# Hybrid decoder trunk: the value copies of the first two recurrence units in their own step, and two PSUM banks exchanged at the recurrence's end

## The diff under test

In the first layer ScalarE copies the values of units 0 and 1 at the end of steps 0 and 1 instead of steps 1 and 2; from unit 2 on nothing is changed, and step 2 has no such copy. At the end of both recurrences the value product of the last unit goes to BA_ instead of BV_, the scores of the last two units to BV_ instead of BA_, and the output products 4 and 7 to BA_ instead of BV_. VectorE's addition of output product 3 moves from the end of its step to ahead of the masking of unit 31's scores. The arithmetic is the same.

```diff
--- before.py
+++ after.py
@@ -1142,13 +1142,19 @@
 
     BF_, BG_, BQ_, BV_, BA_, BK_, BO_, BT_ = range(8)
 
+    def hg_vb(k):
+        return BA_ if k == NU - 1 else BV_
+
+    def hg_ab(k):
+        return BV_ if k >= NU - 2 else BA_
+
     def hg_v_pe(pe, l, k):
         h, g = divmod(k, 4)
         wq = wtile(W["qv", l][h])
         pe.wait_ge(*landed(W["qv", l][h]))
-        pe.wait_ge(*hold(BV_, "hvtk", (l, k)))
+        pe.wait_ge(*hold(hg_vb(k), "hvtk", (l, k)))
         for c in range(4):
-            ins = acc(pe, ps[:, BV_, c * 128:(c + 1) * 128],
+            ins = acc(pe, ps[:, hg_vb(k), c * 128:(c + 1) * 128],
                       [(hT[:, kc, g * GS + c * 128:g * GS + (c + 1) * 128], wq[:, kc, 128:256]) for kc in range(8)])
         ins.then_inc(*up("pe_hV", (l, k)))
 
@@ -1167,12 +1173,13 @@
     def hg_AT_pe(pe, l, k):
         H = hg_H(k)
         kk, qe = H["kk"], H["qq"][:, 0, :]
-        pe.wait_ge(*hold(BA_, "ham", (l, k)))
+        ba = hg_ab(k)
+        pe.wait_ge(*hold(ba, "ham", (l, k)))
         pe.wait_ge(*at("hkk2", (l, k)))
         pe.wait_ge(*at("hqe", (l, k)))
         for c in range(4):
-            acc(pe, ps[:, BA_, c * 128:c * 128 + 64], [(kk[:, c, 0:128], qe[:, c * 128:c * 128 + 64])])
-            acc(pe, ps[:, BA_, c * 128 + 64:c * 128 + 128], [(kk[:, c, 64:192], qe[:, c * 128 + 64:c * 128 + 128])])
+            acc(pe, ps[:, ba, c * 128:c * 128 + 64], [(kk[:, c, 0:128], qe[:, c * 128:c * 128 + 64])])
+            acc(pe, ps[:, ba, c * 128 + 64:c * 128 + 128], [(kk[:, c, 64:192], qe[:, c * 128 + 64:c * 128 + 128])])
         pe.wait_ge(*hold(BT_, "hk2t", (l, k)))
         pbf = ps[:, BT_, 0:256].bitcast(BF16)
         for c in range(4):
@@ -1202,12 +1209,12 @@
         opm_pe(pe, l, 3, BG_)
         hg_SS_pe(pe, l, NU - 2)
         hg_AT_pe(pe, l, NU - 1)
-        opm_pe(pe, l, 4, BV_)
+        opm_pe(pe, l, 4, BA_)
         hg_KV_pe(pe, l, NU - 1)
         opm_pe(pe, l, 5, BF_)
         opm_pe(pe, l, 6, BG_)
         hg_o_pe(pe, l, NU - 1)
-        opm_pe(pe, l, 7, BV_)
+        opm_pe(pe, l, 7, BA_)
         hg_SS_pe(pe, l, NU - 1)
 
     def hg_pe(pe, l):
@@ -1271,6 +1278,11 @@
             ins = acc(pe, ps[:, BO_, c * 128:(c + 1) * 128],
                       [(H["vtk"][:, c, :], H["am"][:, c, :]), (H["sbf"][:, c, :], H["qq"][:, 1, c * 128:(c + 1) * 128])])
         ins.then_inc(*up("pe_hO", (l, k)))
+
+    def hg_v_act(act, l, k):
+        act.wait_ge(*at("pe_hV", (l, k)))
+        act.e.activation(hg_H(k)["vtk"], ps[:, hg_vb(k), :].rearrange("p (a b) -> p a b", a=4), AF.Copy,
+                         scale=-1.0).then_inc(*up("hvtk", (l, k)))
 
     def hg_act(act, l):
         for i in range(NU + 3):
@@ -1335,11 +1347,10 @@
                 else:
                     h = i // 4
                     act.e.activation(hg_LF(i), hg_LF(i), AF.Ln, bias=small[:, 8 + h:9 + h]).then_inc(*up("hL3", (l, i)))
-            if 0 <= i - 1 < NU:
-                k = i - 1
-                act.wait_ge(*at("pe_hV", (l, k)))
-                act.e.activation(hg_H(k)["vtk"], ps[:, BV_, :].rearrange("p (a b) -> p a b", a=4), AF.Copy,
-                                 scale=-1.0).then_inc(*up("hvtk", (l, k)))
+            if l == 0 and i < 2:
+                hg_v_act(act, l, i)
+            elif 0 <= i - 1 < NU and (l > 0 or i > 2):
+                hg_v_act(act, l, i - 1)
             if l > 0 and i == 0:
                 for n in range(2):
                     kv_values_act(act, l, n)
@@ -1381,12 +1392,12 @@
                     nm_h_dve(dve, l, 0, 3)
                     for n in range(2):
                         kv_keys_dve(dve, l, n)
-            if i >= NU and i < NU + 2:
-                opm_dve(dve, l, 2 * (i - NU))
+            for u in {NU: (0,), NU + 1: (2, 3)}.get(i, ()):
+                opm_dve(dve, l, u)
             if 0 <= i - 2 < NU:
                 k = i - 2
                 dve.wait_ge(*at("pe_hT", (l, k)))
-                dve.e.tensor_tensor(hg_H(k)["am"], ps[:, BA_, :].rearrange("p (a b) -> p a b", a=4),
+                dve.e.tensor_tensor(hg_H(k)["am"], ps[:, hg_ab(k), :].rearrange("p (a b) -> p a b", a=4),
                                     maskA[:, None, :].to_broadcast([128, 4, 128]), ALU.mult).then_inc(*up("ham", (l, k)))
             if 0 <= i - 2 < NU:
                 k = i - 2
@@ -1434,7 +1445,7 @@
                 kv_memn_dve(dve, 0, range(2 * (i - 6), 2 * (i - 6) + 2))
             if l == 0 and i in (12, 13):
                 kv_keys_dve(dve, 0, i - 12)
-            for u in {NU: (1,), NU + 1: (3, 4), NU + 2: (5, 6, 7)}.get(i, ()):
+            for u in {NU: (1,), NU + 1: (4,), NU + 2: (5, 6, 7)}.get(i, ()):
                 opm_dve(dve, l, u)
 
     def hg_pool(pool, l):
```

## What the kernel has to compute

```python
LAYER_KINDS = (0, 1, 2, 0)   # 0 = HGRN2, 1 = sliding-window attention, 2 = convolution
...
for layer in range(DEPTH):
    h = rms_norm(x, norm_mix_g[layer])
    ...
    proj = h @ a_w_in[idx]                              # q, f_raw, values, gate, xa queries
    mix = hgrn2_mixer(proj[..., :-XA_WIDTH], lb_all[layer], a_o_norm_g[idx])
    ...
    x = x + jnp.concatenate([mix, xa], axis=-1) @ w_out
    h2 = rms_norm(x, norm_mlp_g[layer])
    x = x + squared_relu_mlp(h2, mlp_w_up[layer], mlp_w_down[layer])

# hgrn2_chunked, one chunk of 64 tokens, S the state of a head
b = jnp.cumsum(gc, axis=2)
attn = jnp.einsum('bhik,bhijk,bhjk->bhij', qc, decay, kc)          # masked scores
o = (jnp.einsum('bhij,bhjv->bhiv', attn, vc)
     + jnp.einsum('bhik,bhkv->bhiv', qc * jnp.exp(b), S))
S = (jnp.exp(b_last[:, :, 0, :])[..., None] * S
     + jnp.einsum('bhjk,bhjv->bhkv', kc * jnp.exp(b_last - b), vc))
```

## The kernel as it stood

| | |
|---|---|
| median of 3 runs | 3740.48 us |
| lowest, highest | 3365.74, 3935.82 us |
| the profiled execution's own time | 3363.85 us |
| its span (slowest core), all cores | 3362.1 us, 3356.6 to 3362.1 us |
| PE busy | 3255.3 us (97%) |
| DVE, ACT, POOL busy | 46%, 53%, 26% |
| chain that ended last, PE's share | 89% |

### Its profile

One profiled execution on the slowest core, in us unless ns is written; L12 is line 12 of the kernel. 1 busy time (PEld: TensorE's weight loads), 2 busy tenths in 40 slices (PEclk: granted clock), 3 DMA queues, 4 the chain that ended last, 5 costly groups with the idle time before them and its releaser, 6 DMA issues.

```text
span 3362.1 us, 54496 instructions; the slowest of 8 cores (3356.6 to 3362.1 us)
## 1 busy us (share of the span) xinstructions
PE 3255.3 (97%) x18494; PEld 1603.4 (48%) x18818; DVE 1550.6 (46%) x2451; ACT 1766.2 (53%) x2749; POOL 883.5 (26%) x1036
## 2 busy tenths in 40 slices
PE   5999999999999999999999999999999999999999
PEld 2666444444454444444445444444456664444444
DVE  4778462113567553222165572221178884621122
ACT  4877463432567465422557765323558874624422
POOL 3888130000332121000120051000158880300000
PEclk9999999999999999999999999999999999999999
DMA  6342223333141124333254514233342221232333
GB/s 151 39 51 29 30 32 52 40 42 48 23 63 14 20 26 57 38 38 38 32 86 112 120 24 66 38 38 38 38 56 34 27 33 26 32 44 38 38 39 113
DMA packets 260938, 160.05 MB, mean 48 GB/s; under 512 B 6848, under 2 KB 249792, under 8 KB 260672
## 3 DMA queue, kind: packets, MB, share of 16 engines
q0 software_dynamic: 226928, 116.24, 28.0%
q1 hardware_dynamic: 33744, 40.31, 3.7%
HBM read 255.98 MB, written 16.78 MB: 81 GB/s over the span
## 4 chain that ended last, share of the span: by engine, by line
PE 89%; DVE 4%; issue 3%; ACT 2%; DMA 1%; another core or an unknown queue 0%; DVEq 0%; POOL 0%; ACTq 0%; SPq 0%; POOLq 0%
PE ps L440 85%; PE ps L546 1%; DVE scr L1405 1%; PE ps L1643 1%; PE ps L1650 1%; DVE hT L573 1%; DVE mixT L1424 0%; DVE scr L1412 0%; DMA xT<-x 0%; DVE scr L1429 0%; PE ps L1179 0%; DMA wslot<-wup 0%; PE ps L450 0%; ACT scr L791 0%; PE ps L2206 0%
## 5 line engine op out<-in xcount | busy, mean ns | idle before, releaser
L440 PE MATMUL ps<-hT,wslot 128*128 128x512 bf16 x6698 | 1515.4, 379 | 26.3 <-DVE xT L882 6.3
L440 PE MATMUL ps<-mixT,wslot 128*128 128x512 bf16 (+1 forms) x4456 | 1038.5, 378 | 10.9 <-DVE xT L882 4.4
L440 PEld LDWEIGHTS ps<-hT,wslot 128*128 128x128 bf16 x6880 | 666.2, 98 | 795.6 <-issue 27.3
L967 DVE TENSOR_TENSOR xT<-ps,xT 128x512 f32<-128x512 f32 x512 | 354.2, 692 | 1217.8 <-PE ps L440 1204.8
L948 ACT ACTIVATE scr<-ps 128x512 f32<-128x512 f32 x512 | 304.8, 595 | 869.9 <-PE ps L440 865.9
L440 PEld LDWEIGHTS ps<-mixT,wslot 128*128 128x128 bf16 x4544 | 442.8, 98 | 537.4 <-issue 14.6
L440 PE MATMUL ps<-scr,wslot 128*128 128x512 bf16 (+1 forms) x1097 | 270.4, 370 | 1.1
L427 POOL DMA_DIRECT2D wslot<-wdn x64 | 56.5, 883 | 788.6 <-PE ps L440 763.4
L950 ACT ACTIVATE mixT<-scr 128x512 bf16<-128x512 f32 x384 | 241.6, 629 | 36.2 <-ACT scr L948 1.1
L427 POOL DMA_DIRECT2D wslot<-wup x64 | 56.8, 888 | 642.7 <-PE ps L440 642.7
L440 PEld LDWEIGHTS ps<-scr,wslot 128*128 128x128 bf16 x1120 | 109.5, 98 | 122.3
(11 more groups left out here) (181 smaller groups left out, 3380.3 us busy)
## 6 DMA issues: line engine op xcount, KB each, us to landing
wslot<-wup POOLq DMA_DIRECT2D x64, 512.0 KB, 6.1
wslot<-wdn POOLq DMA_DIRECT2D x64, 512.0 KB, 5.6
wslot<-win POOLq DMA_DIRECT2D x53, 512.0 KB, 6.5
wslot<-wout POOLq DMA_DIRECT2D x23, 512.0 KB, 5.8
xT<-x SPq DMA_DIRECT2D x8, 1024.0 KB, 21.8
wslot<-wkv POOLq DMA_DIRECT2D x16, 512.0 KB, 7.0
y<-xT SPq DMA_DIRECT2D x6, 1024.0 KB, 4.2
ud<-scr SPq DMA_DIRECT2D x8, 512.0 KB, 6.5
```

The costliest lines, as they stand in the source:

```text
L440: ins = pe.e.matmul(out, a, b, start=i == 0, stop=i == len(pairs) - 1)
L967: dve.e.tensor_tensor(xT[:, o, gs(g)], ps[:, mlp_bank["dn", l, hp, o, g], :], xT[:, o, gs(g)], ALU.add).then_inc(*up("dnadd", (l, hp, o, g)))
```

## A guess before measuring

The prediction took TensorE, 97% busy, as the bound. Gains of 5 us at the start, 5.0 in layer 0 and 5.3 in layer 3, about 15 of 3363.85 us, gave 3349 us, range 3341 to 3361.

## Timing with the edit

The edit hardly moved the run time (-0.43%).

| | before | after |
|---|---|---|
| median of 8 runs | 3367.18 us | 3352.70 us |
| lowest | 3364.49 us | 3350.76 us |
| profiled execution | 3363.85 us | 3353.32 us |
| spans of the 8 cores | 3356.6 to 3362.1 us | 3345.1 to 3351.6 us |

The ratio is 0.9957, with a 95% interval of 0.9943 to 0.9972: 0.43% or 14.5 us less. Some executions of both kernels, among them the one that gave the median of 3740.48 us above, ran at a lower granted clock on one die and are left out of the ratio.

What follows compares the result with a forecast made beforehand.

Steps and rivals of the forecast that it cites:

- The last value product: Ends of layers 0 and 3: in the masked scores' bank it loses its wait, 2.7 and 3.0 us.
- The low clock: Last value product in layers 0 and 3: its half-clock run after the wait goes, gaining 1.3 us in each.
- The addition: Ends of layers 0 and 3: unit 3's addition ahead of the masking removes an output product's wait, 1.0 us each.
- The step that missed at the ends: Ends of layers 0 and 3: TensorE feeds the later steps itself, so these move up with it; no separate size.
- The start: First layer, value products of units 1 and 2: copy waits go, VectorE then paces TensorE; 5 us gained, 2 to 8.
- The rival: Start and ends: norm held back, low clock spreads, new waits replace old; about 3368 us; no chance of its own given.

## Afterwards

### Why the prediction was right, and where its terms were off

**What gained the time.** The change gains 14.5 us of 3367 (ratio 0.9957, interval 0.9943 to 0.9972) because TensorE, busy for 97% of the span, no longer stands waiting for a PSUM bank at three places. By stages of one profiled execution each, medians of 8 cores: 3.4 us at the start, 5.0 us at the end of the recurrence in layer 0, 4.3 us in layer 3, together 12.6 us. The mean of the eight spans fell by 12.7 us in the same two executions. The other 1.9 us of the 14.5 no run here puts down to a cause. The forecast was 3349 us within 3341 to 3361; it came to 3352.7. The forecast gain of about 15 us lies nearer to the 14.5 than its terms deserve: they added up to 15.3 us where the stages show 12.6, and that the whole came so close is in part luck.

**The last value product.** The forecast was that the last value product of the recurrence, put into the bank of the masked scores, which is free by then, loses its wait of 2.7 or 3.0 us for ScalarE's copy. It did: the last two value products stood 6.56 and 6.92 us apart before and 3.74 us after, and as much with the exchange of banks alone. In this kernel a bank with one role tied the product to the reader of the unit before, although another bank stood idle. The Trainium skill, page "PSUM — Partial Sum Buffer", section "PSUM bank collisions raise a hardware error", asks for PSUM to be guarded by semaphores per bank and quadrant, or more simply per bank; the kernel's `hold` does the latter, and no run here shows a collision.

**The low clock.** The forecast added 1.3 us in each layer for a value product at half clock. This holds only for some cores: before, 5 of 8 cores showed it in layer 0 and 4 of 8 in layer 3, after a wait of the same length. Over all three profiled kernels that kept this wait it was 34 of 48 cases (8 cores, two layers each), over the three with the banks exchanged none of 48. Where it occurred, the stretch to the cross-attention was 26.5 to 26.8 us instead of 25.19, so 1.3 to 1.6 us. On the cores that had it the whole gain at an end was 4.9 to 5.2 us, as the forecast has it; on those that did not, only 3.5 us in layer 0 and 3.6 in layer 3. That the median of layer 0 is the 5.0 us of the forecast is thus luck: more than half of the cores ran slow there in this one execution. A product of 32 matmuls of 128 columns took up to 3.57 us against 1.95, at the levels of 1.2 and 2.4 GHz; from the start of the product to that of the next row it was 3.36 us on one such slow core and 1.79 us on a fast one, or 105 and 56 ns for each matmul. The Trainium skill, page "TensorE: Matmul & The Clock Gate", section "Wait — 56ns, not 53.3ns?", gives 106.7 and 55.6 ns from start to start at that width; the trace agrees within 2%.

**The addition.** The forecast was 1.0 us in each layer from adding output product 3 ahead of the masking. With the exchange of banks alone the wait of 1.04 us stayed on all cores, and with the addition moved as well the stretch from the last value product to the cross-attention took another 1.21 and 1.20 us less. The wait was a matter of VectorE's order alone: output product 6 shares the bank of output product 3, which was added only behind the masking and state update of the last unit, 31.

**The step that missed at the ends.** The forecast said that TensorE feeds the later steps itself, so that these move up with it. The first output product (0) does not wait for TensorE alone: it reads the gated output of unit 28, which GpSimd writes. With TensorE earlier this became a new wait of 0.34 us in layer 0 and 0.60 us in layer 3. With the banks exchanged alone, the stretch from the last value product to the cross-attention was 25.70 and 25.96 us against 25.19 on a core of before at full clock: 0.5 and 0.8 us of the gain were given back, all but 0.2 of it in this wait.

**The start.** The forecast was that both waits for ScalarE's copy (5.81 and 4.85 us) go, that VectorE's writes of the normalised stream then pace TensorE, and that 5 us are gained, 2 to 8. Both waits went and VectorE took their place: on one core the waits for the copy fell from 10.7 us to nothing and those for VectorE's writes rose from 1.7 to 8.0 us. The gain in the stretch from the first unit's value product to the fourth's was 3.4 us, 3.1 with this part alone, so the term was too large by 1.6. It is uncertain by some 0.7: with the start left as it was and only the banks at the ends exchanged, the stretch took 51.0 us instead of 51.7. TensorE's idle time in the stretch fell by 4.6 us (14.6 to 10.0, medians), but its busy time rose by some 1.6 (36.7 to 38.2): the matmuls that VectorE's writes released ran in part at the low clock, and this cost more than the two value products gave back at full clock. That price the forecast named but set too low. The mechanism was shown by shortening 16 of VectorE's writes of the normalised stream to an eighth of their columns: in the changed kernel the stretch fell from 48.3 to 40.15 us, in the kernel before only from 51.7 to 47.8, since there the copy still stood late in ScalarE's list. So the move of the copies is worth 3.4 us with VectorE's full writes and 7.7 us with the short ones: a little over half of it was hidden behind the next limit. The clock goes with that limit: one core's granted clock between 50 and 70 us was 0.89 after the change and 1.00 with the short writes, and TensorE's busy time in the stretch fell from 38.2 to 33.7 us; with the full writes TensorE stood idle for some 0.3 us between single matmuls.

**The rival** in the forecast, 3368 us by a held-back norm or a new limit at the ends, did not come about. Of what it named, the new wait at the ends was there, though for GpSimd and only 0.34 and 0.60 us, and the low clock at the start was there too: TensorE's busy time of 38.2 us is 4.5 more than the 33.7 with the short writes, but before the change it had also been 3.0 more. Together they stayed well below the waits removed. The norm was not held back: on the fastest cores its scale for the next token group (L567) was begun 10.17 us after the first value product, before and after.

### What to carry to other kernels

When a wait of the busiest engine is removed, price what stands right behind it: here 10.7 us of waits were worth 3.4, because the next producer came only a little earlier than the old one and the matmuls it released one by one ran in part at the low clock. At the end of a software pipeline, look which fixed-role buffers have already fallen idle and lend one to the product that waits; then check the inputs that other engines deliver to the work that moves up. A low clock after a wait is a cost only on the cores that show it: read all cores before adding it to the sum.

### What was not expected of the hardware

After waits of the same length, 2.7 us in layer 0, the last value product ran at half clock on 5 cores (3.41 to 3.56 us) and at full clock on 3 (1.95 us), in one execution. In layer 3 four cores showed 2.78 to 3.37 us, a part of the product at the low clock. With the start alone changed it was 8 cores in layer 0 and 5 in layer 3, so the number varies between executions. What decides between them, no run here shows.
